# Input-projection and modulation units of a hybrid recurrent layer: issued in one piece instead of two

**Trace summary.** The page is one execution under the profiler, slowest core; times in us unless marked ns, Lnnn a source line. Parts: engine busy times, 40 slices in busy tenths (PEclk is TensorE's granted clock), DMA queues, the critical chain, the costliest instruction groups (busy, mean ns, idle before and its releaser), DMA issues. The chain is left out here.

```text
span 1356.2 us, 24614 instructions
## 1 busy us (share of the span) xinstructions
PE 1245.6 (92%) x10509; PEld 1108.0 (82%) x10509; DVE 611.0 (45%) x1249; ACT 377.3 (28%) x563; POOL 11.6 (1%) x30
## 2 busy tenths in 40 slices
PE   5599989989999996688999999987999999989997
PEld 2478767767777783478999999887999999989996
DVE  1352754566577877445323334445222222353233
ACT  1431451452122221245222222114223223341112
POOL 0001100000000000000000000000000000000000
PEclk9799989989999995588999999998999999989999
DMA  9713422213321301057333323131322333123301
GB/s 306 243 34 93 99 94 95 94 39 122 122 92 31 98 2 32 1 101 136 106 99 85 78 90 97 33 86 40 94 73 81 93 93 83 57 71 87 86 22 66
DMA packets 191025, 117.13 MB, mean 86 GB/s; under 512 B 36650, under 2 KB 189351, under 8 KB 190550
## 3 DMA queue, kind: packets, MB, share of 16 engines
q1 hardware_dynamic: 190358, 115.68, 30.4%
q0 software_dynamic: 576, 0.14, 0.1%
HBM read 108.84 MB, written 6.96 MB: 85 GB/s over the span
## 5 line engine op out<-in xcount | busy, mean ns | idle before, releaser
L746 PE MATMUL ps<-scr_parts 128*128 128x272 f32 x2688 | 522.5, 293 | 18.8 <-DVE hT_parts L2321 8.9
L746 PEld LDWEIGHTS ps<-scr_parts 128*128 128x128 f32 x2688 | 429.6, 191 | 24.4 <-issue 13.3
L746 PE MATMUL ps<-hT_parts,scr_parts 128*128 128x272 f32 x1408 | 391.3, 291 | 0.0
L2223 DVE TENSOR_TENSOR scr_parts<-ring,scr_parts 128x1024 fp32r<-128x1024 f32 (+1 forms) x100 | 128.9, 1289 | 309.1 <-ACT scr_parts L1512 305.8
L746 PEld LDWEIGHTS ps<-hT_parts,scr_parts 128*128 128x128 f32 x1408 | 262.0, 190 | 0.0
L1512 ACT ACTIVATE scr_parts<-ring 128x1024 fp32r<-128x1024 f32 (+1 forms) x100 | 111.1, 1111 | 501.8 <-PE ps L746 492.1
L746 PE MATMUL ps<-hT,ring 128*128 128x272 f32 x960 | 243.3, 407 | 3.0 <-ACT pj L1381 3.0
L746 PEld LDWEIGHTS ps<-hT,ring 128*128 128x128 f32 x960 | 182.0, 195 | 43.4 <-ACT pj L1381 3.1
L746 PE MATMUL ps<-pj_parts,scr_parts 128*128 128x272 f32 x992 | 169.2, 295 | 5.7 <-DVEq L1639 5.7
L746 PEld LDWEIGHTS ps<-pj_parts,scr_parts 128*128 128x128 f32 x992 | 143.2, 192 | 7.3 <-DVEq L1639 6.3
L746 PE MATMUL ps<-scr 64*64 64x64 f32 (+10 forms) x1768 | 101.9, 260 | 21.4 <-DVEq L1639 17.9
(11 more groups left out here) (312 smaller groups left out, 1056.3 us busy)
## 6 DMA issues: line engine op xcount, KB each, us to landing
ring<-in_w_in_dram SPq DMA_DIRECT2D x62, 512.0 KB, 6.4
ring<-in_ada_w_dram SPq DMA_DIRECT2D x48, 512.0 KB, 6.7
ring<-in_ffn_w_in_dram SPq DMA_DIRECT2D x44, 512.0 KB, 4.6
ring<-in_ffn_w_out_dram SPq DMA_DIRECT2D x16, 384.0 KB, 3.3
ring<-in_ffn_w_out_dram SPq DMA_DIRECT2D x16, 320.0 KB, 3.9
ring<-in_w_out_dram SPq DMA_DIRECT2D x8, 512.0 KB, 4.7
x_scratch<-scr SPq DMA_DIRECT2D x1, 2176.0 KB, 13.4
Q<-x_scratch SPq DMA_DIRECT2D x1, 2176.0 KB, 11.2
```

The lines of the kernel that those rows point to most:

```text
L746: return pe.matmul(out, lhsT, rhs, start=start, stop=stop, skip_group_check=True)
L2223: dve.tensor_tensor(lo, src, hi.bitcast(F32), SUB).then_inc(w_split, 1)
```

**Old kernel.**

| | before |
|---|---|
| median of 3 runs | 1358.6 us (1355.88 to 1361.22) |
| profiled execution, its time | 1358.13 us |
| profiled execution, its span | 1356.2 us |
| PE / PEld busy | 1245.6 us (92%) / 1108.0 us (82%) |
| DVE busy | 611.0 us (45%) |
| ACT busy | 377.3 us (28%) |
| hT,ring matmuls (mix units) | x960, 243.3 us busy |

**Computes.**

```python
mod = silu(c) @ ada_w + ada_b                      # 6 x 1024 values for each sequence
h = rms(x, norm1_w) * (1 + sc1) + sh1
proj = h @ w_in                                    # 1024 -> 3864 features of four mixers, and 4096 of gates
# four causal mixers on the same h, each a recurrence over chunks of tokens:
#   gated DeltaNet (delta rule), HGRN2, Mamba-2 SSD, mLSTM, width 256 each
merged = sum over n of sigmoid(gate[n]) * (branch[n] @ w_branch[n])
x = x + gt1 * (merged @ w_out)
x = x + gt2 * swiglu(rms(x, norm2_w) * (1 + sc2) + sh2)
return rms(x, final_norm_w), the states of the four mixers for both groups
```

**Modification.** Every unit becomes one item of the order. Before, a unit was two items of four matmuls of the reduction ("mix"), of one weight slot ("ada"), or of nothing and then everything ("turn"), and chain steps could come between the two. Now all its matmuls are issued together. The estimate counts 3.7 us for a mix unit (before 2 x 1.85), 2.1 us for ada (before 2 x 0.9) and 0.9 us for turn (before 2 x 0.9). The matmuls, the loads, the chains and their costs in the estimate are the same.

```diff
@@ shared_order
-    out, unit, part_, evac = [], 0, 0, []
+    out, unit, evac = [], 0, []
...
-                best = (start, "x", unit, f"part{part_}", "pe")
+                best = (start, "x", unit, "product", "pe")
...
         elif c == "x":
-            free[eng] = start + {"mix": 1.85, "ada": 0.9, "turn": 0.9}[SEQUENCE[t][0]]
-            if part_ == 1:
-                evac.append((free[eng], unit))
-                unit, part_ = unit + 1, 0
-            else:
-                part_ = 1
+            free[eng] = start + {"mix": 3.7, "ada": 2.1, "turn": 0.9}[SEQUENCE[t][0]]
+            evac.append((free[eng], unit))
+            unit += 1
@@ block.tensor
-            def unit_part(u, part_):
-
-                if part_ == 0 and u >= 2:
+            def unit_product(u):
+
+                if u >= 2:
 
                     pe.wait_ge(x_read, u - 1)
                 kind, v = SEQUENCE[u]
                 if kind == "mix":
                     n, c, h = load_of[("mixer", v // 4)], v // 2 % 2, v % 2
-                    if part_ == 0:
-                        landed(pe, n % R, n)
-                    for k in range(4 * part_, 4 * part_ + 4):
+                    landed(pe, n % R, n)
+                    for k in range(KD):
...
                 elif kind == "ada":
-                    n = load_of[("ada2", 2 * v + part_)]
-                    landed(pe, n % R, n)
-                    last = ada_rows_of(ps[:, u % 2, part_ * 256:(part_ + 1) * 256], n % R)
-                elif part_ == 1:
+                    for e in range(2):
+                        n = load_of[("ada2", 2 * v + e)]
+                        landed(pe, n % R, n)
+                        last = ada_rows_of(ps[:, u % 2, e * 256:(e + 1) * 256], n % R)
+                else:
 
                     pe.wait_ge(x_read, POS[("ada", v)] + 1)
                     for c in range(4):
                         last = mm(ps[:, u % 2, c * 9:(c + 1) * 9], rstd[:, c * P:(c + 1) * P], sum_groups)
-                if part_ == 1:
-                    last.then_inc(x_done, 1)
+                last.then_inc(x_done, 1)
...
-                    unit_part(t, int(name[-1]))
+                    unit_product(t)
```

**Forecast.** TensorE bounds the mixer stage while units last, the chains' round trips after; 22 to 28 us added in the tail less 10 us saved gives 12 to 18 us, halved to 7 to 8: 1366 us, 1351 to 1384 us.

**Effect.** The kernel now needs 1.2% more time.

The changed kernel took 1375.35 us (median of 4 runs, 1374.71 to 1376.5), beside 1359.8 us for the kernel before (4 runs, 1355.88 to 1361.22): a ratio of 1.0120 over the runs (1.0114 from the two medians), 95% interval 1.0096 to 1.0144. It became slower.

What follows compares the result with a forecast made beforehand.

Steps and rivals of the forecast that it cites:

- TensorE bounds the stretch with units, the round trips of the chains the stretch behind it: Mixer stage: PE busy 287.94 of 300 us while units last, 47.42 of 70 us after the last unit.
- Units would take 53% of the stretch instead of 51%, and last 10 us less: Mixer stage from 200 us: gaps swallow more unit work, so 153 us of units last about 290 us instead of 300.
- The chains would have 8 to 10 us of PE work left over: At the last unit: chains have done 3 to 5 us less, plus 5 us that fell into the 10 us.
- Each us of it would cost 1/(0.68 x 0.53) = 2.8 us behind the last unit: Tail after the last unit: left-over PE work runs at low clock with gaps, costing 22 to 28 us.
- The raw net of 12 to 18 us: Mixer stage: 22 to 28 us added in the tail against 10 us saved while units last.
- VectorE's queued work absorbs part of the delay, so half of it counts: Stretch with units: VectorE, busy 200.20 of 300 us, keeps queued work; with some idle saved, the net becomes 7 to 8 us.
- Some of the idle 12 us is saved, and fewer switches help: From 200 to 500 us: some unit-chain switches go, and perhaps part of the 12 us that PE idles.
- Truer costs of the small units place the steps better: Strongest opposite case: truer ada and turn costs, fewer idle us and an unchanged tail give 1349 us; faster by over 0.5%: 0.18.

Runs made afterwards that it cites:

- The run with the 1.2 us threshold: Changed kernel, but a unit is taken only where it would start more than 1.2 us before the first-ranked chain step: 1384.5 us, ratio 1.0196.

**Why the prediction came out as it did.**

The main cause of the slowdown, from 1359.8 to 1375.35 us, is that in the order built with whole units the filler is used up too early, and that the chains then run alone, at a low clock and with gaps. The filler is the units: independent products which TensorE (PE) works off between the steps of three chains. The forecast (1366 us, 1351 to 1384 us) named this mechanism and the direction, but mis-sized its terms. In two parts they lasted to 510.2 us of the profiled execution, whole they end at 455.9 us. From there to the end of the chains it took 70.1 us before and 139.5 us after. 69.3 us more against 54.3 us less is 15.0 of the 17.2 us by which the spans differ. In those 15.0 us PE is busy 9.0 us more with the same matmuls and idle 6.0 us more: 13.0 us more behind the last unit, 7.0 us less ahead of it. With units still whole, but issued only where they start over 0.6 us before the next chain step, the last unit ended at 497.7 us and the kernel took 1362.81 us beside 1358.0 us before: two thirds of the loss went, with the matmuls of each unit still in one piece. PE's busy time up to the end of the chains was back at 503.1 us, where it had been 504.3 before the change and 513.3 after it.

How much of this is due to long units rather than to the one order that they happened to give isn't shown. With the mix units in halves and only the small ones joined, at the same estimated costs, the ratio to the kernel before went from 0.9959 to 1.0064.

**TensorE bounds the stretch with units, the round trips of the chains the stretch behind it.** Right. While units lasted, PE was busy 248.48 of 256 us at a clock of 0.99 after the change. Behind the last unit it was busy 101.25 of 139 us at 0.63, and 60.69 of 85 us at 0.56 in the later part of it. The idle time there ended mostly with VectorE. These are the first three lines of PE's waits in the changed kernel, 456 to 603 us (total, times, longest); "DVEq L1635" is the drain that ends each VectorE step of a chain, and the 10.1 us wait stands behind the chains, ahead of the gate product, the first matmuls after them:

```profile
PE ps L743 <- DVEq L1635: 25.6, 18, 5.2
PE ps L743 <- DVE hT_parts L2224: 10.1, 1, 10.1
PE ps L747 <- DVEq L1635: 7.8, 4, 4.6
```

There are 22 waits for VectorE's drained steps, none over 5.2 us, and no waits for loads. The forecast's row for the kernel before (68% busy) began at 506 us and so held the last half unit; from 510 to 580 us PE was busy 45.20 of 70 us, 65%. The granted clock of 0.63 and 0.56 lies between the levels of 2.4 and 1.2 GHz, with a good part of the stretch at the lower: a group of 64 records of 64x64 by 64x4 took 2.03 us beside the units (499.55 us of the kernel before) and 3.58 us behind them (567.36 us of the changed one). The Trainium skill, "TensorE: Matmul & The Clock Gate", section "Loop structure matters more than you think", shows a VectorE copy out of PSUM between output tiles as harmless to the clock, in a loop where the next tile's matmuls follow at once. Here the next step needs VectorE's result, the matmuls don't follow at once, and the trace has the clock low; that agrees with the condition in that section.

**Units would take 53% of the stretch instead of 51%, and last 10 us less.** This term was mis-sized. They took 57% (145.39 of 256 us) and lasted 54.3 us less. A part came from elsewhere: from 200 us on there was less unit time to spend, 145.39 instead of 157.24 us. At the old share that time would have lasted 287 us, 23 us less; the higher share makes the other 31 us. The forecast had no row for how the order reacts; it was set by a guess. A gap in the chains that swallowed a 2.1 us half now swallows a 3.9 us unit.

**The chains would have 8 to 10 us of PE work left over.** Mis-sized too, by a factor of about four. From 200 us to the last unit the chains had 140.7 us of PE before (297.94 - 157.24) and 103.1 us after (248.48 - 145.39), so 37.6 us of chain work moved behind the last unit: 27.4 us are what they did from 456 to 510 us before, and 10.2 us are what they were already behind at 456 us.

**Each us of it would cost 1/(0.68 x 0.53) = 2.8 us behind the last unit.** Too dear. The stretch behind the last unit became 69.3 us longer for 37.6 us of work, 1.8 us per us. With more of the chains still to run it is better filled: PE is busy 73% of it at a clock of 0.63, where it had been 65% at 0.52.

**The raw net of 12 to 18 us.** It held the 15.0 us of the chains by luck. The time saved was forecast at 10 us and was 54.3, the work left over at 8 to 10 us and was 37.6, the price at 2.8 and was 1.8, and the three errors cancel. The measured work at the forecast's price would have given a net of some 50 us.

**VectorE's queued work absorbs part of the delay, so half of it counts.** Wrong. VectorE was not ahead but behind: from 200 to 456 us it had done 6.8 us less than before (159.06 against 165.89 us). With this halving the forecast was 1366 us; without it, 1371 to 1377 us, around the measured 1375.35 us, but by the luck just told.

**Some of the idle 12 us is saved, and fewer switches help.** Right in direction: from 200 to 456 us PE idled 7.5 us instead of 11.9 us. A unit takes 3.93 us in one piece and 2 x 2.10 us in two, and all of PE's work on the weights' ring up to the last unit took 258.8 us of busy time instead of 269.5. These gains are in the sum already, as part of what the shorter stretch is.

**Truer costs of the small units place the steps better.** The forecast had this only on the way to a faster kernel. The runs show a faster kernel with them for halves: with the new costs alone, and units in two parts, it took 1352.44 us beside 1358.0 us, though in the profiled execution half of the gain lay behind the chains (4.9 of 9.9 us), in a part that the order doesn't touch. That the steps are better placed is not shown beyond the other 5.0 us. With whole units the old costs gave a ratio of 1.0146 to the kernel before and the new ones 1.0120, with intervals that overlap. So whole units at the new costs lose about 22 us against halves at the new costs (1.0120 against 0.9959).

**Not foreseen: the hand-over.** The delta rule now ends last, and ScalarE's 4.48 us split of the gate's input waits for it, which makes 4.6 of the 17.2 us between the profiled spans; the rest of the kernel behind it took 2.4 us less. With the delta rule put first on the sample tile they were gone from the profiled execution (first gate product 596.97 instead of 602.88 us), but the median was 1374.8 us, with runs from 1369.73 to 1377.79 us. Whether they count in the median is open. Of the last 0.4% of the whole units taken sparingly, the profiled execution shows where it lies: the chains ended 5.4 us later than before the change, and PE idled 31.9 instead of 25.2 us behind the last unit, where no unit can hold a step up. Why the chains fit together worse there is open.

**What to carry to other kernels.**

Where independent work fills the gaps of latency-bound chains, its last piece is worth more than a tidy issue: count how much chain work is left when the filler ends, and size the pieces by the gaps. The count is a rough guide: 60 and 71 steps left over gave the same time here. The loss doesn't show in PE's share of busy time over the launch (92% and 91%) or in the idle time of the stretch with filler, which even got better, but in where the last piece ends and in PE's busy time for the same matmuls (7.8 us more). The Trainium skill, "Perfetto Trace Analysis", section "Optimization Strategy", says that interleaving regimes whose most-contended engine differs may help. This trace bears on it only in part, as PE is the busiest engine with and without units: what differs is that a stretch with units keeps it 97% busy at a clock of 0.99, and one without them 73% at 0.63. The run with the 1.2 us threshold adds the other side: filler held back too long costs idle time at once (32.7 us of 360, where it had been 12.1 of 310), and the kernel took 1384.5 us.

**What the runs showed that was not expected.**

A build-time order that picks greedily reacts strongly to small inputs. Changing only the estimated cost of 16 small units by 0.3 us up and 0.9 us down, with the same instructions on the same data, made the kernel 0.41% faster (0.27% to 0.55%). Issuing the same 16 units whole as well, while the mix units stayed in halves, made it 0.64% slower than the kernel before, at 1365.67 us beside 1355.95 us. Both do the same matmuls. So a single order says little about the idea behind it: a difference of about 1% between two kernels can come from the order alone.
